# mLSTM value products as three products of rounded parts, masks on the exponentials, and statistics of both directions together

### What does this kernel compute?

```python
# mLSTM, one head, one direction; D_MODEL 1024, 4 heads, DQK 128, DV 256
# d[t, s] = F[t] - F[s] + i[s] for s <= t (reversed order for the second direction)
w    = exp(d - m_t)                       # m_t: running maximum
s_qk = einsum('td,sd->ts', q, k) * w      # zero where s is after t
num  = einsum('ts,sv->tv', s_qk, v)
den  = sum(s_qk, axis=-1)
h    = num / maximum(abs(den), exp(-m_t))
# both directions are added, then
h = h * rsqrt(mean(h * h) + EPS) * gain * sigmoid(o)
```

### Which lines change?

Each value product becomes three: high weights by high values, high weights by the rest of the values, and rest of the weights by high values, each with 258 columns instead of 257. ScalarE makes the high parts (`mvH`, `EPH`), GpSimd the rest of the values (`mvL`) and of the second direction's weights, VectorE that of the first direction's. The exponentials run over both directions for each source tile, the masks are put on them before VectorE's multiplication, and tiles go from engine to engine as they are ready. In the statistics, two operations on two columns take the place of four on one.

```diff
@@ PE, value
-                    pe.wait_ge(P_ready, n)
-                    pe.wait_ge(mask_ready, n)
-                    pe.wait_ge(mv_ready, MH * l + h // 2 * 2 + 2)
-                    pe.wait_ge(vones, l + 1)
+                    pe.wait_ge(mvL_ready, n)
+                    for d in range(2):
+                        pe.wait_ge(EPL_ready[d], 2 * n)
...
-                                last = pe.matmul(b[:, 0:MV + 1], EP[:, d, off:off + P], vaug[:, s, h, :],
-                                                 start=i == 0, stop=i == len(terms) - 1)
+                                hi, dst = EPH[:, d, off:off + P], b[:, 0:MV + 2]
+                                pe.matmul(dst, hi, mvH[:, s, :], start=i == 0, stop=False)
+                                pe.matmul(dst, hi, mvL[:, s, h, :], start=False, stop=False)
+                                last = pe.matmul(dst, EPL[:, d, off:off + P], mvH[:, s, :],
+                                                 start=False, stop=i == len(terms) - 1)
@@ ACT
+            def round_weights(l, h, half):
+                act.wait_ge(P_ready, 2 * (l * MH + h) + half + 1)
+                for d in range(2):
+                    cs = part_of(l, d, half)
+                    act.activation(EPH[:, d, cs], EP[:, d, cs], ACT.Copy).then_inc(EPH_ready, 1)
@@ ACT, weigh
-                    for d in range(2):
-                        b = bank(act, u[f"m{d}"])
-                        for s, row in enumerate(packed(l, d)):
-                            for a, e, off in row:
-                                last = act.activation(EP[:, d, off:off + e - a], b[:, m_cols(l, d, a, e)], ACT.Exp, scale=-1.0,
-                                                      bias=g_col[:, d, s, d * MH + h:d * MH + h + 1])
...
+                    ms = [bank(act, u[f"m{d}"]) for d in range(2)]
+                    for s in range(TT):
+                        for d, a, e, off in rows_of(l, s):
+                            last = act.activation(EP[:, d, off:off + e - a], ms[d][:, m_cols(l, d, a, e)], ACT.Exp, scale=-1.0,
+                                                  bias=g_col[:, d, s, d * MH + h:d * MH + h + 1])
+                            frees = (s, a) == (TT - 1, packed(l, d)[s][-1][0]) and (l < DEPTH - 1 or d)
+                            last.then_inc(free[u[f"m{d}"][0]] if frees else E_ready, 1)
+                    act.wait_ge(mv_ready, MH * l + h // 2 * 2 + 2)
+                    act.wait_ge(vones, l + 1)
+                    act.activation(mvH[:, :, :], vaug[:, :, h, :], ACT.Copy).then_inc(mvH_ready, 1)
+                    round_weights(l, h, 0)
+                elif k == "weigh_late":
+                    round_weights(l, st["h"], 1)
@@ POOL
+            def weights_rest(l, h, half):
+                cs = part_of(l, 1, half)
+                pool.wait_ge(EPH_ready, 4 * (l * MH + h) + 2 * half + 2)
+                pool.tensor_tensor(EPL[:, 1, cs], EP[:, 1, cs], EPH[:, 1, cs].bitcast(F32), ALU.subtract
+                                   ).then_inc(EPL_ready[1], 1)
@@ POOL, weigh
+                    for s in range(TT):
+                        blocks = [(d, off + s * P - a) for d, a, e, off in rows_of(l, s) if a <= s * P < e]
+                        if blocks:
+                            pool.wait_ge(E_ready, e_count(l, h, s))
...
+                            pool.affine_select(out=v, in_=v, compare_op=ALU.is_ge, fill=0.0, base=0,
+                                               pattern=[[sign, P]], channel_multiplier=-sign).then_inc(mask_ready, 1)
+                    pool.wait_ge(mvH_ready, l * MH + h + 1)
+                    pool.tensor_tensor(mvL[:, :, h, :], vaug[:, :, h, :], mvH[:, :, :].bitcast(F32),
+                                       ALU.subtract).then_inc(mvL_ready, 1)
+                    weights_rest(l, h, 0)
+                elif k == "weigh_late":
+                    weights_rest(l, st["h"], 1)
@@ DVE, weigh
-                    dve.wait_ge(E_ready, e_count(l, h))
                     for s in range(TT):
...
+                        dve.wait_ge(E_ready, e_count(l, h, s))
...
+                        dve.wait_ge(mask_ready, mask_count(l, h, s))
...
+                        if s % 2:
+                            for name in ("s0", "s1") if s == 1 else ("s2",):
+                                dve.wait_ge(free[u[name][0]], u[name][1] + 1)
+                            dve.wait_ge(dchain, count[0])
+                            dve.sem_inc(P_ready, 1)
+                    for half in range(2):
+                        cs = part_of(l, 0, half)
+                        dve.wait_ge(EPH_ready, 4 * (l * MH + h) + 2 * half + 1)
+                        dve.tensor_tensor(EPL[:, 0, cs], EP[:, 0, cs], EPH[:, 0, cs].bitcast(F32), ALU.subtract
+                                          ).then_inc(EPL_ready[0], 1)
@@ DVE, value
-                            start_link(dve.tensor_scalar(mstat[:, tt, d:d + 1], bs[d][:, MV:MV + 1], -1.0,
-                                                         g_col[:, 2 + d, tt, d * MH + h:d * MH + h + 1], ALU.mult, ALU.max))
...
-                            start_link(dve.tensor_scalar(mstat[:, tt, 2 + d:3 + d], bs[d][:, MV:MV + 1],
-                                                         mstat[:, tt, d:d + 1], None, ALU.max))
+                        link(dve.scalar_tensor_tensor(out=mstat[:, tt, 0:2], in0=both, scalar=-1.0, in1=least,
+                                                      op0=ALU.mult, op1=ALU.max))
+                        link(dve.tensor_tensor(mstat[:, tt, 2:4], both, mstat[:, tt, 0:2], ALU.max))
```

More of the change, by code:

```diff
@@ L634, in trunk @@
         hM = at("hM", [P, MH, TT, MV], F32, G)
[L635 to L639, removed]
+        vaug = at("vaug", [P, TT, MH, MV + 2], F32, T)
+        mvL = at("mvL", [P, TT, MH, MV + 2], F32R, T)
+        EP = at("EP", [P, 2, EPW], F32, T + 16512)
+        EPL = at("EPL", [P, 2, EPW], F32R, T + 16512)
+        EPH = at("EPH", [P, 2, EPW], F32R, T + 41664)
+        sig_o = at("sig_o", [P, 2, NB, TOK], F32, T + 26752)
+        y_tmp = at("y_tmp", [P, NB, TOK], F32, T + 35008)
+        junk = at("junk", [P, MV], F32, T + 39104)
         g_col = at("g_col", [P, 4, TT, 8], F32, T + 40320)
@@ L649, in trunk @@
         vH = at("vH", [P, TT, PC], F32R, T)
-        vL = at("vL", [P, TT, PC], F32R, T + 45184)
+        vL = at("vL", [P, TT, PC], F32R, T + 45248)
         k_a = at("k_a", [P, NB, TOK], F32, T + 4096)
@@ L657, in trunk @@
         prH = at("prH", [P, 6 * 256], F32R, T + 30720)
-        prL = at("prL", [P, 6 * 256], F32R, T + 39040)
-        q_sq = at("q_sq", [P, NB, TOK], F32, T + 39040)
+        prL = at("prL", [P, 6 * 256], F32R, T + 39104)
+        q_sq = at("q_sq", [P, NB, TOK], F32, T + 39104)
         q_turned = [at(f"q_turned{i}", [P, NB, LAT], F32, a) for i, a in enumerate((T + 30720, T + 36864))]
@@ L688, in trunk @@
         A = o
-        ada_rows = at("ada_rows", [P, 2, PC], F32, o); o += NB * TOK * 4
+        ada_rows = at("ada_rows", [P, 2, PC], F32, o); o += NB * TOK * 4 + 32
+        mvH = at("mvH", [P, TT, MV + 2], F32R, A)
         modT = at("modT", [P, 2, 48, 2], F32, o); o += 768
@@ L792, in trunk @@
         mask_ready = sem("mask_ready")
+        EPH_ready = sem("EPH_ready")
+        EPL_ready = [sem(f"EPL_ready{d}") for d in range(2)]
+        mvH_ready = sem("mvH_ready")
+        mvL_ready = sem("mvL_ready")
         hraw_ready = sem("h_out_ready")
@@ L1772, in _ @@
                         act.wait_ge(full[bk], un + 1)
-                    for d in range(2):
-                        b = bank(act, u[f"m{d}"])
-                        for s, row in enumerate(packed(l, d)):
-                            for a, e, off in row:
-                                last = act.activation(EP[:, d, off:off + e - a], b[:, m_cols(l, d, a, e)], ACT.Exp, scale=-1.0,
-                                                      bias=g_col[:, d, s, d * MH + h:d * MH + h + 1])
-                                frees = (s, a) == (TT - 1, row[-1][0]) and (l < DEPTH - 1 or d)
-                                last.then_inc(free[u[f"m{d}"][0]] if frees else E_ready, 1)
+                    ms = [bank(act, u[f"m{d}"]) for d in range(2)]
[11 more added lines that the diff above has]
+                    round_weights(l, st["h"], 1)
                 elif k in ("value", "norm_h"):
@@ L1924, in _ @@
                         pool.wait_ge(h_ready, h_no[l, 1] + KT)
-                        pool.memset(vaug[:, :, :, MV:MV + 1], 1.0).then_inc(vones, 1)
+                        pool.memset(vaug[:, :, :, MV:MV + 2], 1.0).then_inc(vones, 1)
                         pool.memset(rows["ones"][0:8, :], 1.0).then_inc(orow, 1)
@@ L1935, in _ @@
                     h = st["h"]
[L1936 to L1946, removed]
+                    for s in range(TT):
+                        blocks = [(d, off + s * P - a) for d, a, e, off in rows_of(l, s) if a <= s * P < e]
+                        if blocks:
```

(49 more changed lines are left out.)

### What did one profiled run look like?

The page is one execution under the profiler, slowest core; times in us unless marked ns, Lnnn a source line. Parts: engine busy times, 40 slices in busy tenths (PEclk is TensorE's granted clock), DMA queues, the critical chain, the costliest instruction groups (busy, mean ns, idle before and its releaser), DMA issues.

```text
span 1830.2 us, 24988 instructions
## 1 busy us (share of the span) xinstructions
PE 1805.5 (99%) x10187; PEld 1549.7 (85%) x10187; DVE 1052.3 (57%) x1538; ACT 724.8 (40%) x1011; POOL 176.7 (10%) x178
## 2 busy tenths in 40 slices
PE   7999999999999999999999999999999999999998
PEld 5887788888888888878888888788999999999997
DVE  5435635654557665467665645655557556566555
ACT  3424434544222222343232223444546544445444
POOL 2100101102110101220000000301110110120000
PEclk9999999999999999999999999999999999999999
DMA  9221122222543443535444536133142385565553
GB/s 312 92 93 47 35 84 67 70 70 70 173 148 98 158 165 106 183 106 198 138 138 141 190 96 195 54 130 94 53 133 93 122 253 185 183 225 178 191 184 116
DMA packets 214290, 245.55 MB, mean 134 GB/s; under 512 B 5836, under 2 KB 186400, under 8 KB 214176
## 3 DMA queue, kind: packets, MB, share of 16 engines
q1 hardware_dynamic: 213872, 243.85, 41.2%
q10 hardware_dynamic: 304, 0.10, 0.0%
HBM read 242.89 MB, written 1.05 MB: 133 GB/s over the span
## 4 chain that ended last, share of the span: by engine, by line
PE 92%; DVE 2%; ACT 2%; issue 1%; DMA 0%; POOL 0%; DVEq 0%; ACTq 0%; POOLq 0%
PE pp L1213 19%; PE pp L1217 19%; PE pp L1214 19%; PE pp L1221 4%; PE pp L1220 4%; PE pp L1222 4%; PE pc L1410 3%; PE pp L1144 2%; PE pp L1145 2%; PE pp L1146 2%; PE pc L1104 2%; PE pc L1103 2%; PE pc L1105 2%; PE pc L1482 1%; PE pc L1317 1%
## 5 line engine op out<-in xcount | busy, mean ns | idle before, releaser
L1989 DVE TENSOR_TENSOR wL<-raw,wH 128x1024 fp32r<-128x1024 f32 (+1 forms) x360 | 441.8, 1268 | 357.1 <-ACT wH L1526 355.0
L1213 PE MATMUL pp<-hH,wH 128*128 128x512 f32 (+1 forms) x1708 | 569.4, 344 | 0.6 <-ACT hH L1747 0.3
L1214 PE MATMUL pp<-hH,wL 128*128 128x512 f32 (+1 forms) x1708 | 560.2, 338 | 0.0
L1526 ACT ACTIVATE wH<-raw 128x1024 fp32r<-128x1024 f32 x360 | 361.1, 1051 | 454.8 <-DMA raw<-in_w_in 201.7
L1217 PE MATMUL pp<-hL,wH 128*128 128x512 f32 (+1 forms) x1708 | 439.3, 338 | 1.4 <-POOL hL L1920 0.8
L1213 PEld LDWEIGHTS pp<-hH,wH 128*128 128x128 f32 x1708 | 323.4, 189 | 43.3 <-issue 8.3
L1214 PEld LDWEIGHTS pp<-hH,wL 128*128 128x128 f32 x1708 | 323.6, 189 | 35.0 <-issue 1.0
L1217 PEld LDWEIGHTS pp<-hL,wH 128*128 128x128 f32 x1708 | 294.0, 189 | 37.6 <-POOL hL L1920 1.6
L1221 PE MATMUL pp<-yL,wH 128*128 128x512 f32 (+1 forms) x320 | 114.3, 357 | 0.0
L1220 PE MATMUL pp<-yH,wH 128*128 128x512 f32 (+1 forms) x320 | 114.3, 357 | 0.0
L1222 PE MATMUL pp<-yH,wL 128*128 128x512 f32 (+1 forms) x320 | 114.2, 357 | 0.0
(11 more groups left out here) (286 smaller groups left out, 2343.2 us busy)
## 6 DMA issues: line engine op xcount, KB each, us to landing
raw<-in_w_in SPq DMA_DIRECT2D x83, 1024.0 KB, 5.2
raw<-in_w_up SPq DMA_DIRECT2D x32, 1024.0 KB, 5.4
raw<-in_w_down SPq DMA_DIRECT2D x32, 1024.0 KB, 5.1
pair_W<-in_w_ada SPq DMA_DIRECT2D x10, 2048.0 KB, 8.1
ada_Y<-in_w_ada SPq DMA_DIRECT2D x10, 1024.0 KB, 11.1
ada_H<-in_w_ada SPq DMA_DIRECT2D x8, 1024.0 KB, 12.2
raw<-in_w_proj_m SPq DMA_DIRECT2D x8, 1024.0 KB, 5.0
raw<-in_w_proj_a SPq DMA_DIRECT2D x8, 1024.0 KB, 5.2
```

Source lines behind the costliest of these rows:

```text
L1213: pe.matmul(dsts[b], wh[b], hi[:, kt, ts_], start=first, stop=False)
L1214: pe.matmul(dsts[b], wl[b], hi[:, kt, ts_], start=False, stop=False)
L1526: act.activation(wH[:, p % HIGH, a:a + KH, :], raw[place_of[p]][:, a:a + KH, :], ACT.Copy).then_inc(wH_ready, 1)
L1989: dve.tensor_tensor(wL[place_of[p]][:, ks, :], raw[place_of[p]][:, ks, :], wH[:, p % HIGH, ks, :].bitcast(F32), ALU.subtract).then_inc(wL_ ...
```

### How long did it take before?

| what | value |
|---|---|
| median of 3 runs | 1832.34 us (1830.58 to 1833.92) |
| profiled execution, its own time | 1831.94 us |
| its span | 1830.2 us |
| TensorE busy | 1805.5 us (99%) |
| VectorE, ScalarE, GpSimd busy | 1052.3, 724.8, 176.7 us |
| share of the chain that ended last, TensorE | 92% |
| value product, L1410, in that chain | 3% |
| granted clock, 125 to 250 us | 1.00 |
| TensorE busy in 175 to 200 us | 24.27 of 25 us |
| layer 1, one head: square root starts, transposes start | 1273.04, 1276.29 us |

### What was predicted before the run?

TensorE, nearly always busy in both layers' mLSTM heads, was taken as the bound. Terms -11 - 1 + 7.5 + 4.5 = 0, plus 1.5 us for handshakes and interference, gave 1834 us, range 1828 to 1841.

### Faster or slower?

New time over old: 1.0060, so slower.

| | us |
|---|---|
| before, median of 5 runs | 1832.01 (1830.58 to 1833.92) |
| after, median of 5 runs | 1841.99 (1839.57 to 1845.87) |
| ratio after to before | 1.0060, 95% interval 1.0046 to 1.0073 |
| after, profiled execution: time, span, granted clock | 1845.87, 1844.1, 0.994 |

The five runs after have granted clocks of 0.998 (span 1837.8 us), 0.996 (1840.1, 1840.3, 1842.4) and 0.994 (1844.1, the profiled one). The runs with the lower clock are the longer ones; the profiled run of before had 0.998.

The account below looks back on a forecast made before the run.

Parts of the forecast that it names:

- The three rounded products: Value products on TensorE: three rounded at about 0.363 us replace one fp32 at 0.443, saving 6.4 and 4.5 us, 11 in all.
- The copies on ScalarE: Copies queued before the previous head's norm root delay TensorE's transposes: 7.5 us in layer 0, 4.5 us in layer 1.
- ScalarE is last: Before the norm's transposes ScalarE finishes last, so faster VectorE and GpSimd exchange doesn't help; GpSimd's rests, about 5.5 us, end earlier.
- The sum is zero: Over both layers' mLSTM heads, savings of 11 and 1 us cancel added stalls of 7.5 and 4.5 us.
- 1.5 us on top: Added to the sum for handshakes and for GpSimd and VectorE getting in each other's way: 1.5 us.
- The interleaved exponentials: In layer 0 they free the first direction's bank about 1.5 us later, holding back two score products.
- the later stall: TensorE's wait for the previous head's norm transposes, 2.5 us later in layer 0, about 1.5 us in layer 1, per head.
- the merged statistics: On VectorE they save about 0.4 us per token tile, of which 1 us was counted.
- The way to the faster side: ScalarE's copies are quicker or overlap TensorE's waiting, so half the stalls appear: about 1826 us; chance of faster 0.20.

### Why was the prediction wrong?

The forecast was "no measurable change, 1834 us". Measured: 1842.0 against 1832.0 us, ratio 1.0060 (1.0046 to 1.0073), slower, and outside the range of 1828 to 1841 us.

**The main cause.** The rounding of exponentials and values, done between the exponentials of a head and the transposes of the previous head's norm, keeps TensorE idle there for 2.0 to 2.2 us in each of six heads (12.5 us of waits). With the roundings of these heads cut to two columns, and products and order kept, these waits went and the kernel took 1827.5 us, 0.9979 of before. Of the idle time 4.8 us came from VectorE and GpSimd working on the rests of the weights side by side and holding each other up: with these rests on VectorE alone the kernel took 1833.0 us, 1.0011 of before, against 1.0060. And behind five of the six waits of the profiled run TensorE's clock fell to 1.2 GHz, which cost another 4.8 us: with the waits filled by products of no use the kernel took 1837.2 us, 1.0034 of before.

Step by step, as the prediction put it:

1. *The three rounded products save 0.08 us a block, 11 us in all.* Right in kind, too big. The 0.443 us for an fp32 block came from dividing a stretch of 34 instructions by its whole length, with the last product's own duration in it. From start to start an fp32 instruction takes 0.217 us (20 blocks without a wait take 8.68 us), a block 0.433 us, so 0.07 us are saved, 9.5 us in 136 blocks. Against one fp32 product with all else alike, the value block of 20 went from 8.68 to 7.67 us, 0.05 us a block. In part that is because TensorE, now quicker, waits for VectorE to free banks (0.5 us of such waits in three heads).

2. *The copies on ScalarE put the transposes 2.5 us later in three heads of layer 0 and 1.5 us later in three of layer 1, 12 us together.* The size was nearly right, the reason was not. From the start of the head's maxima they came 2.35, 3.11 and 2.84 us later in layer 0 and 1.80 us in each head of layer 1, 13.7 us together. But the copies did not end last in any of the six heads (next step), so that the nearness of the two numbers is in part luck. What the copies would cost alone was not measured.

3. *ScalarE is last; what VectorE and GpSimd do beside it hardly matters.* Here the reasoning failed. In head 2 of layer 0 the root ended at 188.99 us, 9.08 us after the exponentials began, a little earlier than I had put it (9.4). But the reciprocal began at 190.07, as VectorE was at its rests until 190.14 by the records. In all six heads the reciprocal waited for VectorE's rests, 1.0 to 1.1 us in layer 0 and 0.5 us in layer 1. I had given GpSimd 5.5 us for its rests and VectorE's I had left out. They took turns: GpSimd's rest of the values ended at 186.78, VectorE's 896 columns then at 187.73, GpSimd's 896 at 189.73, VectorE's 384 at 190.14 (2.486 us for what takes 0.546 us without GpSimd beside it), GpSimd's 384 at 191.0. Then the scaling of the norm was held up as well: 1.67 us instead of 1.14 in layer 0, 1.16 us instead of 0.62 in layer 1. The Trainium skill's page "SBUF — State Buffer", section "Who interferes with whom", says that a VectorE instruction with two inputs in SBUF contends with a GpSimd instruction that reads SBUF, and that the pair of ports that they share is locked by one of them at a time. The trace agrees for the rests: VectorE's two end 0.95 and 0.41 us behind GpSimd's, and without GpSimd beside them such rests took 1.08 and 0.546 us. The two engines' work on the rests of the weights cost 1.03 us a head in layer 0 and 0.57 us in layer 1, 4.8 us in six heads, by the start of the transposes with and without it: some 1.5 us of that by a later reciprocal, nearly all in layer 0, and some 3.2 us by the slower scaling. More than that may be due to the two engines, as GpSimd's rest of the values still held up VectorE's first rest in the kernel that had all rests of the weights on VectorE (1.93 us against 1.08); this was not tried apart.

4. *The sum is zero, and 1.5 us on top, for handshakes and for GpSimd and VectorE getting in each other's way.* The second of these alone was 4.8 us, as step 3 has it. And the clock stood in the sum at nothing. In the profiled run after, the granted clock is under 1.00 in five spells in the heads, each worth about 1.7 us. In layer 1, TensorE sat idle for 2.00 us until 1282.55 us, and in the stretches from 1282 to 1286 and to 1290 us the clock was 0.71 and 0.86. When two products of no use filled this wait, the transposes started no earlier, the clock stayed at 1.00, and the kernel took 1.0034 of before instead of 1.0060: 4.8 us are the clock's. That is less than the five spells because the profiled run was the slowest of its five. It had a clock of 0.994, the profiled run with filled waits 0.999 with one spell outside the heads, so the median's 0.996 stands for some three spells, 5 us, by estimate. The Trainium skill's page "TensorE: Matmul & The Clock Gate", section "Part 1: The HAM clock gate", describes two levels, 1.2 GHz for an idle engine and 2.4 GHz for a busy one. The trace agrees on the levels: in the spell behind 1282.55 us the products of 258 columns start 0.215 us apart, at full clock 0.12 us.

   A filled wait still left 6.2 us (0.0034 of 1831 us) of the measured 11. In the timelines the heads of this kernel are 2.8 us longer than before in layer 0 and 1.75 us in layer 1, 4.6 us together: 13.7 us of later transposes less some 9 us of shorter value blocks. The remaining 1.6 us match a wait in the attention of layer 1. TensorE waits there 1.4 to 2.4 us for ScalarE in all five kernels with the three products (the one after, and those with the roundings cut to two columns, with the rests of the weights on VectorE, with the norm ahead of the rounding, and with the waits filled). In the three with an fp32 product (before, the new order alone, and all rounding kept with one product) it doesn't wait there at all. So the wait comes with the products and not with the rounding. Why it does was not tried and stays open.

5. *The interleaved exponentials hold a bank 1.5 us longer, and the later stall swallows it; the merged statistics give 1 us.* Right, as far as was measured. Score products wait 1.2 us in two heads, TensorE waits for the transposes anyhow, and order and statistics alone, without rounding and new products, made 0.9993 (0.9983 to 1.0002), no difference. In that trace the value block of a head of layer 0 is 0.37 us shorter, 1.5 us in four heads.

6. *The way to the faster side: ScalarE's queue isn't last.* It wasn't, but the condition was put the wrong way round: something slower was last, so the time went up, not down. Moving the norm ahead of the rounding on ScalarE and VectorE didn't help either. The transposes then came without a wait in five of six heads, the value product waited 15.9 us in six heads instead, and the kernel took 1854.2 us (1.0124). The chain of copies and rests is longer than TensorE's work beside it, wherever the norm stands.

The two losses go together. With the rests of the weights on VectorE alone, the transposes came 4.8 us earlier in all, the longest idle time was 1.4 us, no low spell stood in the heads of the profiled run, and 9 of the 11 us were gone (1.0011 instead of 1.0060). The 4.2 us beyond the earlier transposes fit what the filled waits gave back in clock.

### What carries over to other kernels?

When rounding into high and rest parts is moved onto three engines to save TensorE a little, lay out all three queues up to the next thing that TensorE needs, and count VectorE's and GpSimd's subtractions of two inputs in SBUF one after the other, not side by side. Here the scaling of the norm on VectorE, behind its subtractions, was held up by GpSimd too. Compare the sum with the work that TensorE has meanwhile: some 9 us of shorter value blocks were paid for with 13.7 us of later transposes. Price an idle TensorE by what follows it too: six waits of 2 us cost another 4.8 us in clock. In the one profiled run where they were at most 1.4 us, no low spell stood behind them.

### What did the runs show of the hardware?

- A VectorE subtraction of 128x384 fp32 took 0.546 us alone and 2.486 us beside GpSimd's subtraction of 128x896, which itself took 2.981 us. A VectorE one of 128x896 took 1.940 us behind GpSimd's of 128x1032, and 1.08 us alone.
- A VectorE scaling of 128x256 with one input tile took 0.343 us, and 0.879 us where it began beside GpSimd's last subtraction. Four of them took 1.14 us without GpSimd's subtractions beside them, and 5.70 us beside them in one head of the kernel with the norm ahead of the rounding.
- TensorE's granted clock fell for two stretches of 4 us (0.71 and 0.86) behind an idle time of 2.00 us, and with that idle time filled by 1.88 us of products it stayed at 1.00. Not each wait of that length was followed by a low spell: the one before 191.99 us (2.16 us of idle) was not, and with fp32 products and all rounding kept only two of six were. And not each spell follows a wait: the one in the kernel before, in 796 to 804 us, has a TensorE that was busy for all of 788 to 796 us ahead of it.
- The same kernel after had spans of 1837.8 us at a clock of 0.998 and 1844.1 us at 0.994. Only the second was profiled, so that it is inferred and not shown that the number of such spells makes most of the spread between its runs.
